# Dummy matmuls, five split slots, a later softmax scale and a reordered start in a two-block kernel on one core

### Which function is being tuned?

```python
def first_block(x, ...):
    x = mixer_sublayer(x, ...)
    x = x + hierarchical_moe(rmsnorm(x, norm2_g), ...)   # 4 groups x 8 experts, top 2
    return rmsnorm(x, final_g)

# second_block
h = rms_norm(x, norm_mix_pre)
q, k, v, u, gates = split(h @ w_in)
y_a = chunk_band_attention(q, k, v, rel_bias) @ w_attn_out
y_b = multiscale_pool(u, w_pool_group, pool_scale) @ w_pool_out
...
# one chunk of the attention
sc = einsum('bqhd,bkhd->bhqk', q_c, k_c) * scale + bias
p = softmax(where(valid, sc, -1e30))
return einsum('bhqk,bkhd->bqhd', p, v_c)
...
x = x + rms_norm(mix @ w_o, norm_mix_post)
x = x + rms_norm(conv_gated_ffn(rms_norm(x, norm_ffn_pre)), norm_ffn_post)
```

### What does the change do?

It touches several stages. At the start, the first weight tile is fetched and split ahead of the tiles of x. A Sqrt activation without a use ahead of the head norm goes. The raw places of the expert weights become eleven (seven own), the split ones five; VectorE splits units 1 and 2 no longer at the end of `route`, behind a signal of GpSimd, but at the start of `experts`. `keep_clock` is called in `route` (70, 90 and 40 products), in the norm of block two (24 twice), at the end of `mix_output` (30 and 40) and at the start of `ffn_up` (20). ScalarE alone copies the values v out of PSUM. In the attention the probabilities are no longer scaled: GpSimd spreads the inverse sums over columns, TensorE transposes them by a product with the identity, and VectorE multiplies the result; a turn now comes ahead of the product with the values of the item before.

```diff
--- before.py
+++ after.py
@@ -53,9 +53,9 @@
 NOWHERE = 4 * SEQ
 NL = GROUPS + EXPERTS
 UNIT = 2 * D
-OWN_SLOTS = 9
+OWN_SLOTS = 7
 RAW_SLOTS = OWN_SLOTS + TT * D // UNIT
-SPLIT_SLOTS = 4
+SPLIT_SLOTS = 5
 
 
 def _units():
@@ -347,11 +347,10 @@
             def x_tile(t):
                 sp.dma_start(x[:, t, :], A["x"][0, t * P:(t + 1) * P, :]).then_inc(x_tile_in[t], 16)
 
-            for t in range(2):
-                x_tile(t)
+            weight_tile(0)
+            x_tile(0)
             sp.dma_start(m.params[:], A["params"]).then_inc(params_in, 16)
-            weight_tile(0)
-            for t in range(2, 5):
+            for t in range(1, 5):
                 x_tile(t)
             weight_tile(1)
             for t in range(5, TT):
@@ -457,6 +456,7 @@
                 act.wait_ge(full_done, t + 1)
                 nc.scalar.activation(hT[0][:, :, t * P:(t + 1) * P], full[:, t % 2, :, :], ACT.Copy).then_inc(high_done, 1)
 
+            ring.high(act, 0, 0, first=True)
             act.wait_ge(m.eps_set, 1)
             for t in range(TT):
                 act.wait_ge(x_tile_in[t], 16)
@@ -466,8 +466,6 @@
                 act.wait_ge(summed, t + 1)
                 nc.scalar.activation(rms[:, t:t + 1], sums[:, t:t + 1], ACT.Sqrt, bias=m.eps[:], scale=1.0 / D) \
                     .then_inc(rms_done, 1)
-                if t == 1:
-                    ring.high(act, 0, 0, first=True)
                 if t >= 2:
                     leave(t - 2)
             leave(TT - 2)
@@ -565,6 +563,7 @@
                 nc.vector.tensor_tensor(filt.lag_dif[:, n, :], taps[:, 0, :], taps[:, 1, :], ALU.subtract).then_inc(filt.lags_done, 1)
 
             nc.vector.memset(m.eps[:], EPS).then_inc(m.eps_set, 1)
+            ring.rest(dve, 0, 0)
             dve.wait_ge(params_in, 16)
             for t in range(TT):
                 dve.wait_ge(rms_done, t + 1)
@@ -573,8 +572,6 @@
                 if t >= 2:
                     dve.wait_ge(turned, t - 1)
                 nc.vector.tensor_scalar(scaled[:, t % 2, :], x[:, t, :], rstd[:, t:t + 1], None, ALU.mult).then_inc(scaled_done, 1)
-                if t == 1:
-                    ring.rest(dve, 0, 0)
                 if t >= 1:
                     turn_out(t - 1)
             turn_out(TT - 1)
@@ -1170,7 +1167,6 @@
                 nc.scalar.activation(hT[:, t % 2, :, :].rearrange("p (b k) c -> p b (k c)", b=2), ps_t[:], ACT.Copy) \
                     .then_inc(hT_done, 1)
 
-            nc.scalar.activation(norm_rstd[:, 0:1], m.eps[:], ACT.Sqrt)
             for c in range(KT):
                 if c >= 2:
                     act.wait_ge(mean_mm[0], c - 1)
@@ -1436,7 +1432,6 @@
         places_done = sem("places_done")
         list_mm = sem("row_list_mm")
         ids_done = sem("row_ids_done")
-        gather_begun = sem("first_gather_begun")
         steps = Steps(sem("route_steps"))
         block = mem.enter_context(nc.Block())
 
@@ -1448,6 +1443,7 @@
         @block.tensor
         def _(pe):
 
+            keep_clock(nc, m, router.clock[:], 70)
             pe.wait_ge(pairs_done, 1)
             nc.tensor.matmul(ps[:, 1, 0:(TT + 1) * EXPERTS], m.ones[:], earlier[:].rearrange("p t e -> p (t e)"),
                              start=True, stop=False)
@@ -1455,12 +1451,14 @@
                                     start=False, stop=True)
             last.then_inc(rank_mm, 1)
 
+            keep_clock(nc, m, router.clock[:], 90)
             pe.wait_ge(places_done, 1)
             for slot in range(2):
                 for t in range(TT):
                     last = nc.tensor.matmul(ps[0:CAP, 0, 0:BLOCKS], at_row[:, slot, t, :], in_block[:, slot, t, :],
                                             start=(slot == 0 and t == 0), stop=(slot == 1 and t == TT - 1))
             last.then_inc(list_mm, 1)
+            keep_clock(nc, m, router.clock[:], 40)
 
         @block.gpsimd
         def _(pool):
@@ -1468,7 +1466,6 @@
             pool.wait_ge(rows.blank, 1)
             pool.wait_ge(ids_done, 1)
             rows.take(pool, 0, m.row_ids[:, 0:1])
-            pool.sem_inc(gather_begun, 1)
 
         @block.scalar
         def _(act):
@@ -1599,9 +1596,6 @@
             nc.vector.scalar_tensor_tensor(out=m.row_ids[:], in0=listed, scalar=float(NOWHERE), in1=second[:],
                                            op0=ALU.add, op1=ALU.add).then_inc(ids_done, 1)
             nc.vector.tensor_scalar(m.out_ids[:], listed, float(NOWHERE), None, ALU.add)
-            dve.wait_ge(gather_begun, 1)
-            for n in (1, 2):
-                weights.rest(dve, n)
 
 
 def experts(nc, m, A, weights, taken):
@@ -1938,8 +1932,9 @@
                     weights.rest(dve, n + SPLIT_SLOTS - 1)
 
             count = over_count(dve)
+            weights.rest(dve, 1)
             x_in(0)
-            for n in range(3, SPLIT_SLOTS - 1):
+            for n in range(2, SPLIT_SLOTS - 1):
                 weights.rest(dve, n)
             for b in range(EXPERTS + 1):
                 if b:
@@ -1988,7 +1983,7 @@
             weights = ExpertWeights(nc, m, places, A)
             weights.add_parts(nc, places)
             rows = Rows(nc, m, places)
-            with nc.psum_tensor("route_ps", [P, 2, BANK], F32) as m.router.ps:
+            with nc.psum_tensor("route_ps", [P, 2, BANK], F32) as m.router.ps, nc.psum_tensor("route_clock", [P, P], F32) as m.router.clock:
                 route(nc, m, A, m.router, weights, rows)
             experts(nc, m, A, weights, rows)
 
@@ -2152,6 +2147,9 @@
                 for k in range(KT):
                     last = nc.tensor.transpose(turn_ps(t)[:, k // 4, k % 4, :], scaled[:, t % 2, k * P:(k + 1) * P], m.ident[:])
                 last.then_inc(turned, 1)
+                if t in (2, 3):
+                    pe.wait_ge(row_done, 1)
+                    keep_clock(nc, m, bank(0, 0)[:, 0:P], 24)
                 if t >= TT - EARLY:
                     j = t - (TT - EARLY)
                     if j == 0:
@@ -2262,8 +2260,8 @@
                 split += 1
             n = NW - 1
             act.wait_ge(ring.used[n % S], n // S + 1)
-            for t in range(0, TT, 2):
-                nc.scalar.activation(m.v[:, t, :], ps[:, t // 2, t % 2, :], ACT.Copy)
+            for t in range(TT):
+                last = nc.scalar.activation(m.v[:, t, :], ps[:, t // 2, t % 2, :], ACT.Copy)
 
         @block.gpsimd
         def _(pool):
@@ -2368,10 +2366,6 @@
             while split < NW:
                 ring.rest(dve, split % S, split // S)
                 split += 1
-            n = NW - 1
-            dve.wait_ge(ring.used[n % S], n // S + 1)
-            for t in range(1, TT, 2):
-                nc.vector.tensor_copy(m.v[:, t, :], ps[:, t // 2, t % 2, :])
 
 
 WINDOW_STEPS = [sum(i + 2 for i in range(g + 1)) for g in range(HT)]
@@ -2396,6 +2390,8 @@
         total = sb("total", [P, N, 2])
         inv = sb("inv_total", [P, N, 2])
         probT = sb("probT", [P, 2, 2 * KEY_TILES, P])
+        spread = sb("inv_spread", [P, 2, 2, HEAD])
+        scale = sb("inv_across", [P, 2, P])
         ps_s = mem.enter_context(nc.psum_tensor("score_ps", [P, 2, 2 * BANK], F32))
         ps_p = mem.enter_context(nc.psum_tensor("prob_ps", [P, 3 * BANK], F32))
         ps_o = mem.enter_context(nc.psum_tensor("att_ps", [P, BANK], F32))
@@ -2406,7 +2402,8 @@
         turned = sem("prob_turned")
         probT_done = sem("probT_done")
         inv_done = sem("inv_done")
-        scaled = sem("prob_scaled")
+        spread_done = sem("spread_done")
+        scale_done = sem("inv_across_done")
         pv_mm = sem("pv_mm")
         attT_done = sem("attT_done")
         block = mem.enter_context(nc.Block())
@@ -2452,7 +2449,7 @@
                 for at in range(2 * nk):
                     h, j = at // nk, at % nk
                     if j == 0:
-                        pe.wait_ge(scaled, 2 * n + h + 1)
+                        pe.wait_ge(exp_done, 2 * n + h + 1)
                     if at % PER_BANK == 0 and n:
                         pe.wait_ge(probT_done, copies_before(n - 1) + min(at // PER_BANK + 1, copies(n - 1)))
                     last = nc.tensor.transpose(ps_p[:, at * P:(at + 1) * P], score[:, n % R, h, j * P:(j + 1) * P], m.ident[:])
@@ -2468,18 +2465,20 @@
                 for j in range(nk):
                     for h in range(2):
                         head = (2 * c + h) * HEAD
-                        last = nc.tensor.matmul(ps_o[HEAD * h:HEAD * (h + 1), 0:P],
+                        nc.tensor.matmul(ps_o[HEAD * h:HEAD * (h + 1), 0:P],
                                          m.v[:, i + 1 - nk + j, head:head + HEAD], probT[:, n % 2, h * nk + j, :],
                                          start=(j == 0), stop=(j == nk - 1))
-                last.then_inc(pv_mm, 1)
+                pe.wait_ge(spread_done, n + 1)
+                nc.tensor.matmul(ps_o[:, P:2 * P], spread[:, n % 2, :, :].rearrange("p h d -> p (h d)"), m.ident[:],
```

(35 more changed lines are left out.)

### What did one profiled run look like?

How to read it: one execution, slowest core, us unless ns; L and a number is a source line. 1 busy time by engine, 2 the same in 40 slices (tenths; PEclk the granted TensorE clock), 3 DMA queues, 4 the chain that set the end, 5 groups by cost and what they waited for, 6 DMA issues and landing times. The chain is left out here.

```text
span 2612.5 us, 28098 instructions
## 1 busy us (share of the span) xinstructions
PE 2415.7 (92%) x10992; PEld 1826.1 (70%) x10992; DVE 1602.9 (61%) x1763; ACT 1061.8 (41%) x1273; POOL 389.3 (15%) x219
## 2 busy tenths in 40 slices
PE   7999988949999999974998889999969999999998
PEld 6776545836666666644776668887858888887887
DVE  5551665357999999868212762223589998874443
ACT  4221103216777777755212651112344343433332
POOL 3110301011222222310300000000032323210000
PEclk9999998959999999986999989999989999999999
DMA  5121032169999999966310001113202223226343
GB/s 159 41 72 47 20 108 89 77 261 331 379 373 382 380 359 377 369 248 243 109 57 17 1 25 48 48 48 145 81 33 89 93 78 97 73 83 225 124 157 137
DMA packets 192067, 397.24 MB, mean 152 GB/s; under 512 B 16246, under 2 KB 119798, under 8 KB 175560
## 3 DMA queue, kind: packets, MB, share of 16 engines
q1 hardware_dynamic: 182728, 378.76, 40.8%
q0 software_dynamic: 9216, 16.80, 2.1%
HBM read 357.75 MB, written 47.18 MB: 155 GB/s over the span
## 5 line engine op out<-in xcount | busy, mean ns | idle before, releaser
L1359 DVE TENSOR_TENSOR expert_rest<-expert_raw,expert_high 128x2048 fp32r<-128x2048 f32 x135 | 306.0, 2289 | 42.3 <-ACT expert_high L1353 40.5
L1353 ACT ACTIVATE expert_high<-expert_raw 128x2048 fp32r<-128x2048 f32 x135 | 258.0, 1913 | 31.5 <-PE expert_up_ps L143 7.7
L141 PE MATMUL up_ps<-blocks_high,up_operand_high 128*128 128x512 f32 x616 | 241.8, 392 | 14.5 <-DVE plain_blocks_rest L2945 11.7
L143 PE MATMUL up_ps<-blocks_high,up_operand_rest 128*128 128x512 f32 x616 | 241.1, 391 | 0.0
L3076 POOL TENSOR_TENSOR res<-res 128x512 f32<-128x512 f32 x22 | 30.7, 1397 | 822.8 <-DVE plain_blocks_rest L2945 596.6
L1743 POOL DMA_INDIRECT expert_rows<-y_rows,out_ids x32 | 89.3, 2790 | 419.5 <-DVE y_rows L1703 419.5
L141 PE MATMUL down_ps<-w_down_high,prod_high 128*128 128x512 f32 x352 | 138.4, 393 | 8.1 <-DVE w_down_rest L185 8.1
L3162 DVE TENSOR_TENSOR up_operand_rest<-res,up_operand_high 128x512 fp32r<-128x512 f32 x154 | 143.7, 944 | 3.0 <-ACT up_operand_high L3118 3.0
L141 PEld LDWEIGHTS up_ps<-blocks_high,up_operand_high 128*128 128x128 f32 x616 | 116.6, 189 | 40.4 <-issue 16.2
L1359 DVE TENSOR_TENSOR expert_rest<-res,expert_high 128x2048 fp32r<-128x2048 f32 x57 | 129.5, 2290 | 18.3 <-ACT expert_high L1353 17.8
L142 PE MATMUL down_ps<-w_down_rest,prod_high 128*128 128x512 f32 x352 | 137.9, 392 | 0.0
(11 more groups left out here) (424 smaller groups left out, 5902.4 us busy)
## 6 DMA issues: line engine op xcount, KB each, us to landing
expert_raw<-in_w_down_dram SPq DMA_DIRECT2D x46, 1024.0 KB, 21.1
expert_raw<-in_w_up_dram SPq DMA_DIRECT2D x45, 1024.0 KB, 20.2
expert_raw<-in_w_gate_dram SPq DMA_DIRECT2D x44, 1024.0 KB, 18.6
res<-in_w_up_dram SPq DMA_DIRECT2D x88, 256.0 KB, 4.0
res<-in_w_down_dram SPq DMA_DIRECT2D x44, 512.0 KB, 4.1
res<-in_w_gate_dram SPq DMA_DIRECT2D x20, 1024.0 KB, 21.8
res<-in_w_in_dram SPq DMA_DIRECT2D x38, 512.0 KB, 4.5
res<-in_w_up_dram SPq DMA_DIRECT2D x19, 1024.0 KB, 22.2
```

The costliest lines, as they stand in the source:

```text
L141: nc.tensor.matmul(out, w_high, x_high, start=start, stop=False)
L143: return nc.tensor.matmul(out, w_rest, x_high, start=False, stop=stop)
L1353: self.nc.scalar.activation(self.high_part[:, n % SPLIT_SLOTS, :], self.raw[n % RAW_SLOTS], ACT.Copy) \
L1359: self.nc.vector.tensor_tensor(self.rest_part[:, s, :], self.raw[n % RAW_SLOTS], self.high_part[:, s, :].bitcast(F32), ALU.subtract).then_ ...
```

### How fast was the old version?

| | before |
|---|---|
| median of 3 runs | 2612.74 us (2610.58 to 2614.47) |
| profiled execution: own time, span | 2614.47 us, 2612.5 us |
| TensorE matmul busy | 2415.7 us (92%) |
| VectorE busy | 1602.9 us (61%) |
| ScalarE busy | 1061.8 us (41%) |
| GpSimd busy | 389.3 us (15%) |
| mean granted clock of TensorE | 0.96 |

### Did it help?

Change in run time: +0.56%.

The changed kernel takes 2627.66 us (median of 4 runs, 2625.42 to 2628.78) against 2612.80 us: 14.9 us or 0.56% slower, ratio 1.0056 with a 95% interval of 1.0039 to 1.0074. The two profiled executions differ less, 10.9 us in span (2612.5 and 2623.4 us), since the one of before was its slowest and the one of after its fastest.

The account below looks back on a forecast made before the run. TensorE was taken as busy at full clock for most of the span, with VectorE's chain setting the routing's end. Routing +9, attention -4, copies +2 made +7 us; less 2 to 3 us, 2617 us, between 2599 and 2632 us.

Parts of the forecast that it names:

- routing, up to the third expert: Routing and start of the experts: dummies delay ranks and lists, a warm clock gives about 7 us back; loses 9 us.
- raw places: rest of the experts, reload of the residual: Experts: two raw places fewer, counted among parts giving about 0, since TensorE, not the transfers, paces the experts.
- attention: Attention: VectorE drops scalings and a reciprocal, TensorE then limits an item at 3.4 us; at most 8 us back, 4 counted.
- copies of v: Four more copies of v on ScalarE, 0.45 us each, cost 2 us.
- parts with no row of their own: Parts of the change without a profile row may give 2 to 3 us, taken off the sum of +7 us.
- The two delays forecast: Routing: 70 dummies make the ranks come about 7 us late, 90 dummies add about 9 us more.
- the last 40: End of the routing: the last 40 dummies, some 9 us, fit into the 10.19 us of the gather.
- 7 us come back from the warm clock: Routing and experts' start: half of two products' 2.2 and 4.9 us, plus 3 to 4 us of half-clock work.
- The strongest way to faster: Dummies of only 0.12 us all fit the waits; routing gains 7 us, attention 6 us, time about 2600 us.
- together about 0: The start, the table load, two raw places fewer and the dummies outside the routing together give about 0.

### Why the prediction had the way right and the size too small

**The main cause of the slower kernel is the 70, 90 and 40 dummy products in the routing.** With them taken out of the changed kernel it took 2611.74 us instead of 2627.66 us, 15.9 us less; added alone to the kernel before they cost 12.2 us (2626.05 us against 2613.86 us). A real product whose operands are there still starts only when the dummies ahead of it end, and VectorE's chain waits for that product: 7.62 us for the ranks and 6.42 us for the lists, against 1.02 us and nothing in the changed kernel without these dummies.

**The forecast was 2617 us, slower, with a range of 2599 to 2632 us.** The time lies in the range and the way is right, but the forecast had 4 us more than before and 14.9 us were measured. Term by term, with what the two profiled executions show (they differ by 10.9 us):

| term, us | forecast | measured |
|---|---|---|
| routing, up to the third expert | +9 | +11.2 |
| raw places: rest of the experts, reload of the residual | 0 | +2.6 |
| attention | -4 | -6.4 |
| copies of v | +2 | +1.5 |
| block two's projection and the end of the mix, where the other dummies are | 0 | +0.9 |
| start and end of the kernel | 0 | +1.1 |
| "parts with no row of their own" | -2 to -3 | nothing left |
| sum | +4 | +10.9 |

The last deduction rested on no row. Parts that the sum had left out did give something, the moved splits about 2.3 us and the stage of block two's norm as much, but others took as much again.

**Right: how long the dummies last and by how much they overrun.** From an existing float32 product of 256 columns, 1.06 us at half clock, a dummy was put at 0.22 to 0.27 us at full clock. It took 0.225 us. The 70 together took 18.5 us where 17 were forecast, as the first of them still ran at half clock. The two delays forecast, 7 and 9 us, came out as 7.7 us before the ranks and 8.0 us more before the lists (from the end of the logits 20.3 against 12.6 us to the ranks, and from there 21.0 against 13.1 us to the lists, changed kernel with and without these dummies).

**Wrong: that the last 40 fit into the wait for the gather.** The forecast took the 10.19 us idle of the kernel before. But the change also moved two weight splits of VectorE, 4.49 us together, out of the routing's end. In the kernel before they run beside GpSimd's first gather instruction, which takes 3.21 us there and 1.27 us without them, and without dummies the wait is then only 8.0 us. The 40 last 9.16 us, and the other engines cross the stage's barrier only after them: from the start of VectorE's step that reads the lists to the row transposes it is 10.2 us with them and 7.7 us without. They cost 2.5 us where 0 was forecast. In the kernel before this stretch is 9.9 us without dummies and 10.2 us with them, so there they cost only 0.3 us; these 2.2 us are the larger part of why the dummies cost 15.9 us in the changed kernel and 12.2 us in the kernel before.

**Wrong, the mis-sized term: that 7 us come back from the warm clock.** Half of the products' 2.2 and 4.9 us and 3 to 4 us at the experts' start had been counted. The shorter product of the lists gave 2.6 us (from its start to VectorE's reading 2.7 instead of 5.3 us), because in the overrun VectorE stood waiting for it; the saving on the ranks is within the 8.0 us above; the first two experts gave 2.0 us (30.3 us with the dummies, 32.3 us without). The clock fell to 0.5 again 1.5 us after the first expert's products began: they run at 0.63 us each from 603.38 us, though the dummies had ended only 6 us earlier. So the sum of the same terms is 7.7 + 8.0 + 2.5 - 2.6 - 2.0 = 13.6 us, which is also what the two traces differ by at the third expert, counted from the end of the logits, instead of the 9 us forecast. Against the kernel before it is 11.2 us, since the moved splits give about 2.3 us back.

**The strongest way to faster did not hold.** It asked for a dummy of 0.12 us. Even the dummies that fit gained nothing: the kernel before with 30, 42 and 40 of them took 2613.85 us, the same as without. The lists were ready 2.2 us earlier, and VectorE came to read them at the same time as before, since it works through its own steps and a split until then. A faster engine off the path gave nothing. The last 40 ended 4.5 us ahead of the row transposes and the experts began at half clock, so what dummies that reach up to the experts' start would give without delaying them is not shown.

**Wrong: that two raw places fewer cost nothing, as TensorE paces the experts.** It does for some 25 of the 32, at 17.58 us each. But six weight units take the transfers a little longer than that, some 18.4 us, and the difference is drawn from the units fetched during the routing. With eleven places instead of thirteen this stock runs out earlier: the last six periods average 18.4 us instead of 17.7 us. The kernel before with this edit alone took 4.1 us more: 5.6 us longer in the experts, 3.4 us given back as the residual's reload starts earlier, and the rest in a later stage that varies by as much among the other kernels. The share of the transfers, 1.02 from 1000 to 1060 us of the kernel before with TensorE busy 60.00 of the 60 us, could have warned: both were at their limit, and averages of the stage's middle do not tell which one limits its end.

**Right in mechanism, small in size: the attention.** VectorE was relieved and TensorE, with its added product, then limited an item. The forecast counted 4 of at most 8 us; the kernel before with nothing but the new attention took 2607.13 us, 6.4 us less than without it, with TensorE busy 59.99 of 60 us. The same edit also moved the transposes ahead of the product with the values, and the two were not separated. The four more copies of v cost 1.5 us, forecast 2 us. The forecast's 0.45 us a copy came from a window that ends within the last of the four; eight copies took 4.03 us, 0.50 us each.

**Near 0 in sum, by luck: the other dummies.** They were in the rest that was forecast as "together about 0". The stage with the 24 dummies twice, block two's norm and projection, is 2.9 us shorter with them. Of these, 1.3 us lie at its front, where the products of the projection start while the norm still runs, and start at full clock. The other 1.6 us come behind a pause of TensorE some 140 us later, after which the clock falls in the changed kernel without dummies and not with them; but it does not fall either in the kernel before with nothing but the new attention, so these are not shown to be the dummies' work. The 30, 40 and 20 at the end of the mix and the start of the feed-forward overran their wait and cost 2.5 us. Without all dummies the kernel took 2610.86 us, with these two groups alone 2611.74 us, which does not differ by the measurement.

Left open: what the new order at the start, the Sqrt that was taken out and the fifth split place do. None of them was run alone. The router's logits end at 543.65 to 544.58 us in the three kernels that have these edits and at 544.15 to 546.21 us in the five that have not, a spread as large as any gain. Why VectorE's splits slow the gather instruction is open too; no run changes only that.
